# The way from each mixer into its mixture of experts: work split by token halves, products of zeros, another order of loads

**Profiler page.** One profiled execution on the slowest core, in us unless ns is written; L12 is line 12 of the kernel. 1 busy time (PEld: TensorE's weight loads), 2 busy tenths in 40 slices (PEclk: granted clock), 3 DMA queues, 4 the chain that ended last, 5 costly groups with the idle time before them and its releaser, 6 DMA issues.

```text
span 1377.7 us, 19818 instructions
## 1 busy us (share of the span) xinstructions
PE 1159.3 (84%) x8288; PEld 643.0 (47%) x8288; DVE 371.0 (27%) x932; ACT 266.4 (19%) x485; POOL 20.7 (2%) x28
## 2 busy tenths in 40 slices
PE   6898697998868888786999999979897877868887
PEld 3575544444423343332687776454443433423343
DVE  2446623111101011110556653241110111101011
ACT  2224212101111011110233444021110101101010
POOL 0012100000000000000000000000000000000000
PEclk9999897999999999999999999979999999999999
DMA  9720093899999999999952235626999999999997
GB/s 394 287 79 0 29 399 122 363 428 428 429 428 428 430 428 428 429 429 427 426 230 90 98 119 206 231 112 234 429 428 430 428 428 429 430 426 429 430 427 323
DMA packets 32438, 453.57 MB, mean 329 GB/s; under 512 B 3600, under 2 KB 3728, under 8 KB 5008
## 3 DMA queue, kind: packets, MB, share of 16 engines
q1 hardware_dynamic: 32256, 452.51, 78.6%
q10 hardware_dynamic: 144, 0.52, 0.1%
HBM read 451.97 MB, written 1.05 MB: 329 GB/s over the span
## 4 chain that ended last, share of the span: by engine, by line
PE 51%; DMA 36%; DVE 8%; ACT 2%; issue 2%; SPq 2%; POOL 0%; DVEq 0%
DMA ring<-in_moe_units 35%; PE bank L710 9%; PE bank L630 8%; PE bank L660 8%; PE bank L610 5%; PE bank L412 4%; PE bank L650 4%; PE bank L824 4%; PE bank L558 2%; DVE xT L1455 2%; SPq L337 1%; PE bank L420 1%; PE bank L781 1%; PE bank L586 1%; PE bank L768 1%
## 5 line engine op out<-in xcount | busy, mean ns | idle before, releaser
L630 PE MATMUL bank<-ring,xT 128*32 128x256 f32 x3584 | 235.1, 403 | 69.9 <-DMA ring<-in_moe_units 57.0
L660 PE MATMUL bank<-hT,pgT 128*128 128x512 f32 x512 | 244.8, 622 | 0.0
L630 PEld LDWEIGHTS bank<-ring,xT 128*32 128x32 f32 x3584 | 113.4, 111 | 200.9 <-DMA ring<-in_moe_units 101.0
L660 PEld LDWEIGHTS bank<-hT,pgT 128*128 128x128 f32 x512 | 96.0, 198 | 138.1 <-issue 121.3
L1460 DVE TENSOR_TENSOR he<-sg,bank 128x128 f32<-128x128 f32 x64 | 18.4, 288 | 418.4 <-ACT sg L1009 418.4
L710 PE MATMUL bank<-h,ring 128*128 128x256 f32 x576 | 130.4, 382 | 0.0
L710 PEld LDWEIGHTS bank<-h,ring 128*128 128x128 f32 x576 | 107.3, 190 | 18.6 <-issue 5.1
L1015 ACT ACTIVATE hT<-bank 128x512 f32<-128x512 f32 x64 | 38.2, 598 | 307.4 <-PE bank L650 307.4
L650 PE MATMUL bank<-ring,heT 128*32 128x512 f32 x512 | 66.1, 636 | 21.7 <-DMA ring<-in_moe_units 13.1
L1009 ACT ACTIVATE sg<-bank 128x128 f32<-128x128 f32 x64 | 17.8, 278 | 334.3 <-PE bank L630 334.3
L610 PEld LDWEIGHTS bank<-sel,xn 128*128 128x128 f32 x512 | 64.0, 200 | 21.4 <-issue 13.7
(11 more groups left out here) (293 smaller groups left out, 959.8 us busy)
## 6 DMA issues: line engine op xcount, KB each, us to landing
ring<-in_moe_units SPq DMA_DIRECT2D x144, 2048.0 KB, 26.8
extra<-in_moe_units SPq DMA_DIRECT2D x48, 2048.0 KB, 33.9
ring<-in_od_in_units SPq DMA_DIRECT2D x10, 2048.0 KB, 26.8
ring<-in_ev_in_units SPq DMA_DIRECT2D x6, 2048.0 KB, 24.1
ring<-in_od_out_units SPq DMA_DIRECT2D x4, 2048.0 KB, 7.8
ring<-in_ev_out_units SPq DMA_DIRECT2D x2, 2048.0 KB, 14.5
x<-in_x SPq DMA_DIRECT2D x2, 512.0 KB, 5.7
out<-x SPq DMA_DIRECT2D x4, 256.0 KB, 2.1
```

The costliest lines, as they stand in the source:

```text
L630: last = mm(bank[4 + e % 2][32 * j:32 * j + 32, 0:256], xT[:, 4 * part + k, CAP * e:CAP * e + CAP], w[:, k, :, 256 * (j // 2) + j % 2:256 ...
L660: last = mm(bank[2 * t + h][:, :], pgT[:, e, t, :], ys[:, e % 2, 512 * h:512 * h + 512], start=False, stop=closed)
```

**Old kernel.**

| what | value |
|---|---|
| time, median of 3 | 1381.04 us (1380.85 to 1381.04) |
| the profiled execution's own time | 1379.72 us |
| its span | 1377.7 us |
| PE busy | 1159.3 us (84%) |
| DVE busy | 371.0 us (27%) |
| ACT busy | 266.4 us (19%) |
| DMA read and written | 453.57 MB, mean 329 GB/s |
| chain that ended last | PE 51%, DMA 36%, DVE 8% |

**Reference program.**

```python
def hier_moe(h, wg, bg, we, be, w1, w3, w2):      # h = rmsnorm(x, ffn_norm[layer])
    gprob = softmax(t @ wg + bg); gval, gidx = top_k(gprob, 1)
    elog = (t @ we + be).reshape(T, 4, 8)[..., the chosen group]
    eprob = softmax(elog); ev, ei = top_k(eprob, 2); ev = ev / sum(ev)
    gate = one_hot(8 * gidx + ei) * gval * ev, summed over the two
    for e in range(32):
        y += gate[:, e:e+1] * ((silu(t @ w1[e]) * (t @ w3[e])) @ w2[e])
```

**Modification.**

- The loads: `FIRST` has another order, and other units share places: (2,2) of a step lies where (0,1) was, and (3,0) where (0,2) was. Later steps load in the order `LATER` instead of the order of use.
- x is transposed by token halves into two banks each; the copies out of the banks no longer multiply by the norm's gain, which is multiplied into the router's weights once, early in layer 0. The squares are summed on ScalarE, and the inverse root is taken on VectorE alone.
- `turnover` multiplies zeros on TensorE: 9 products before the first transposes of the kernel, 9 after the router's scores, 11 after the ranks.
- The first step stands ahead of the loop; its `sel` and `pg` are made on VectorE from the ranks and gates themselves, before the number of rounds is known, and no longer from GpSimd's tables.

```diff
-FIRST = [(0, 0), (0, 1), (1, 0), (0, 2), (1, 2), (1, 1), (2, 2), (3, 0), (3, 1), (3, 2), (2, 0), (2, 1)]
-SHARED = {(0, 0): (2, 0), (0, 1): (2, 1), (2, 0): (0, 0), (2, 1): (0, 1)}
+FIRST = [(0, 0), (0, 1), (0, 2), (1, 0), (1, 1), (1, 2), (2, 0), (2, 1), (3, 1), (3, 2), (2, 2), (3, 0)]
+LATER = [(0, 0), (1, 0), (1, 1), (0, 1), (1, 2), (0, 2), (2, 0), (2, 1), (2, 2), (3, 0), (3, 1), (3, 2)]
+PLACES = {(0, 0): 0, (0, 1): 1, (2, 2): 1, (0, 2): 2, (3, 0): 2, (2, 0): 3, (2, 1): 4, (3, 1): 5, (3, 2): 6,
+          (1, 0): RING, (1, 1): RING + 1, (1, 2): RING + 2}
+SHARED = {(0, 1): (2, 2), (2, 2): (0, 1), (0, 2): (3, 0), (3, 0): (0, 2)}
+SECOND = ((2, 2), (3, 0))
...
                 with sp.Fori(0, last_step) as i:
-                    for e in range(GROUP):
-                        for part in range(3):
-                            if (e, part) in SHARED and e >= 2:
+                    for e, part in LATER:
+                        if (e, part) in SECOND:
                             sp.wait_ge(used[layer], (i + 1) * STEP_UNITS + finished(*SHARED[e, part]))
...
+            def turnover(b, n):
+                for _ in range(n):
+                    mm(bank[b][:, :], zero_b[:, 0:P], zero_b, start=True, stop=True)
...
+            def raw_transposes(n):
+                for t in range(NT):
+                    pe.wait_ge(x_new, HT_NEW[n] + 2 * t + 2)
+                    for k in range(KT):
+                        last = tr(bank[HT_BANK[n] + 2 * t + k // 4][:, P * (k % 4):P * (k % 4) + P], x[:, t, P * k:P * k + P], ident)
+                        if k % 4 == 3:
+                            last.then_inc(hT_ps, 1)
...
             def moe(layer, n):                       # TensorE
-                norm_transposes(n)
-                hT_ready(n)
-                pe.wait_ge(in_sm, 16)
+                raw_transposes(n)
+                pe.wait_ge(wr_ok, 1)
                 for t in range(NT):
                     for k in range(KT):
+                        if k % 4 == 0:
+                            pe.wait_ge((hT_v, hT_a)[k // 4], 2 + 2 * n + t + 1)
...
+                turnover(7, 9)
                 pe.wait_ge(rt_sel, layer + 1)
...
                 last.then_inc(rk_ps, 1)
-                pe.wait_ge(rt_ok, layer + 1)
-                last_step = pe.value_load(...)
+                turnover(7, 11)
...
-                with pe.Fori(0, last_step) as i:
+                step(0, False)
+                pe.wait_ge(rt_ok, layer + 1)
+                last_step = pe.value_load(...)
+                with pe.Fori(1, last_step) as i:
...
             def moe(layer, n):                       # ScalarE
-                norm_take(n, V_FFN + 8 * layer)
-                norm_root_both(n)
+                for t in range(NT):
+                    act.wait_ge(x_new, HT_NEW[n] + 2 * t + 2)
+                    fn(xn[:, t, :], x[:, t, :], ACT.Square, accum_out=st[:, t:t + 1]).then_inc(sq_ok, 1)
+                    act.wait_ge(hT_ps, 4 * n + 2 * t + 2)
+                    fn(hT[:, 4:8, P * t:P * t + P], bank[HT_BANK[n] + 2 * t + 1][:, :]..., ACT.Copy).then_inc(hT_a, 1)
...
             def moe(layer, n):                       # VectorE
-                norm_take(n, V_FFN + 8 * layer)
-                norm(n, 1)
-                newton(st[:, 8:10], st[:, 6:8], st[:, 2:4], st[:, 10:12], (rms_ok, 1))
+                for t in range(NT):
+                    dve.wait_ge(hT_ps, 4 * n + 2 * t + 1)
+                    v_.tensor_copy(hT[:, 0:4, P * t:P * t + P], bank[HT_BANK[n] + 2 * t][:, :]...).then_inc(hT_v, 1)
+                dve.wait_ge(sq_ok, HT_SQ[n] + 2)
+                ch.link(ts(st[:, 2:4], st[:, 0:2], 1.0 / D, EPS, ALU.mult, ALU.add))
+                root(8, 6, 2, 10, 2, (rms_ok, 1))
...
                 stt(rk, bank[5][:, 0:64]..., 1.0, s32[:, 0, :, :], ALU.add, ALU.mult).then_inc(ga_ok, 1)
+                for t in range(NT):
+                    ins = stt(sel[:, 4 * t:4 * t + 4, :], bc(rk[:, t, 0:GROUP]...), 1.0, bc(iota...), ALU.subtract, ALU.is_equal)
+                ins.then_inc(m["s_ok"], 1)
+                ch.put(v_.tensor_reduce(rr[:, 0:1], bank[5][:, 64:96], AX.X, ALU.max))
+                for t in range(NT):
+                    ins = tt(pg[:, t, :, :, :], bc(sel...), bc(s32[:, 2, t, 0:GROUP]...), ALU.mult)
+                ins.then_inc(m["pg_ok"], 1)
...
+                step(0)
+                nr = dve.value_load(rounds[0:1, layer:layer + 1], min_val=1, max_val=ROUNDS)
+                with dve.Fori(1, nr * NGROUPS) as i:
```

More of the change, by code:

```diff
@@ L40 @@
 ORDER = [(e, part) for e in range(GROUP) for part in range(3)]
-FIRST = [(0, 0), (0, 1), (1, 0), (0, 2), (1, 2), (1, 1), (2, 2), (3, 0), (3, 1), (3, 2), (2, 0), (2, 1)]
-PLACES = {(0, 0): 0, (2, 0): 0, (0, 1): 1, (2, 1): 1, (1, 0): 2, (2, 2): 3, (3, 0): 4, (3, 1): 5, (3, 2): 6,
-          (0, 2): RING, (1, 2): RING + 1, (1, 1): RING + 2}
-SHARED = {(0, 0): (2, 0), (0, 1): (2, 1), (2, 0): (0, 0), (2, 1): (0, 1)}
+FIRST = [(0, 0), (0, 1), (0, 2), (1, 0), (1, 1), (1, 2), (2, 0), (2, 1), (3, 1), (3, 2), (2, 2), (3, 0)]
[4 more added lines that the diff above has]
+SECOND = ((2, 2), (3, 0))
 C_ID, C_M3, C_STRICT, C_ADM, C_CS, C_IOTA, C_THR = 0, 128, 512, 640, 1152, 1280, 1312
@@ L85 @@
 HT_BANK = (4, 4, 0)
+HT_SQ = (0, 2, 6)
+HT_NEW = (0, 0, 20)
 SSD_AT = [(4, 1), (4, 3), (5, 1), (5, 3), (6, 0), (6, 2), (6, 3), (7, 0), (7, 2), (7, 3), (8, 0), (8, 2), (8, 3), (9, 0), (9, 2), (9, 3)]
@@ L258, in build @@
         sq_ok, rms_ok = sem("sq_ok"), sem("rms_ok")
-        x_new = sem("x_new")
+        zero_ok = sem("zero_ok")
+        x_new, wr_ok = sem("x_new"), sem("wr_ok")
         dch, ach, pch = sem("dch"), sem("ach"), sem("pch")
@@ L321, in moe_full @@
             both = (e, part) in SHARED
-            return 16 * (before + 1 + (both and e >= 2)), 32 if both else 16
+            return 16 * (before + 1 + ((e, part) in SECOND)), 32 if both else 16
         block = ctx.enter_context(nc.Block())
@@ L348, in _ @@
                     elif layer == 1:
-                        sp.wait_ge(used[0], last_step * STEP_UNITS + finished(*((2, 0), (2, 1), (1, 0), (2, 2), (3, 0), (3, 1), (3, 2))[v]))
+                        sp.wait_ge(used[0], last_step * STEP_UNITS + finished(*((0, 0), (2, 2), (3, 0), (2, 0), (2, 1), (3, 1), (3, 2))[v]))
                     mix_unit(layer, v)
@@ L365, in _ @@
                 with sp.Fori(0, last_step) as i:
-                    for e in range(GROUP):
-                        for part in range(3):
[L369 to L373, removed]
+                    for e, part in LATER:
+                        if (e, part) in SECOND:
+                            sp.wait_ge(used[layer], (i + 1) * STEP_UNITS + finished(*SHARED[e, part]))
+                        else:
+                            sp.wait_ge(used[layer], i * STEP_UNITS + finished(*SHARED.get((e, part), (e, part))))
+                        moe_unit(layer, e, part, ((i + 1) % NGROUPS) * GROUP + e)
             for h in range(2):
@@ L384, in _, with norm_transposes @@
             mm, tr = nc.tensor.matmul, nc.tensor.transpose
+            def turnover(b, n):
+                for _ in range(n):
+                    mm(bank[b][:, :], zero_b[:, 0:P], zero_b, start=True, stop=True)
             def loaded(layer, unit):
                 pe.wait_ge(full[layer][slot_of(layer, unit)], full_at(layer, unit))
-            def norm_transposes(n):
+            def norm_transposes():
                 for t in range(NT):
[L392 to L396, removed]
+                    pe.wait_ge(xn_ok, t + 1)
                     for k in range(KT):
                         c0 = 256 * (k % 2) + P * t
-                        last = tr(bank[HT_BANK[n] + k // 2][:, c0:c0 + P], src[:, t, P * k:P * k + P], ident)
+                        last = tr(bank[4 + k // 2][:, c0:c0 + P], xn[:, t, P * k:P * k + P], ident)
                         if t == 1 and k % 2:
                             last.then_inc(hT_ps, 1)
-            def hT_ready(n):
-                pe.wait_ge(hT_v, 4 * n + 4)
-                pe.wait_ge(hT_a, 4 * n + 4)
+            def raw_transposes(n):
[5 more added lines that the diff above has]
+                            last.then_inc(hT_ps, 1)
             def rows_product(layer, unit, n, banks):
@@ L433, in _ @@
             pe.wait_ge(in_con, 16)
-            norm_transposes(0)
-            hT_ready(0)
+            pe.wait_ge(zero_ok, 1)
+            pe.wait_ge(in_x[0], 16)
+            turnover(0, 9)
+            norm_transposes()
+            pe.wait_ge(hT_v, 4)
+            pe.wait_ge(hT_a, 4)
             for u in range(4):
@@ L600, in moe @@
                 last.then_inc(rk_ps, 1)
-                pe.wait_ge(rt_ok, layer + 1)
-                last_step = pe.value_load(rounds[0:1, 2 + layer:3 + layer], min_val=NGROUPS - 1, max_val=ROUNDS * NGROUPS - 1)
+                turnover(7, 11)
                 pe.wait_ge(xn_ok, 2 * n + 2)
@@ L678, in step @@
                     scatter(3)
```

(89 more changed lines are left out.)

**Forecast.** It took DMA as the bound from 250 us to the first mixture's end. Earlier stream starts, 11.5 us at the first transition and the second alike, gave 23 less 2 for later ends: 21 us, so 1360 us, range 1350 to 1370.

**After the run.** Change in run time: -1.4%.

The kernel takes 1361.01 us with the change (1360.59 to 1361.73) against 1380.94 us for the kernel before beside it: 19.9 us less, a ratio of 0.9859 with a 95% interval of 0.9845 to 0.9873. The profiled execution took 1361.73 us, its span is 1359.4 us, 18.3 us shorter than before.

What follows compares the result with a forecast made beforehand.

Steps and rivals of the forecast that it cites:

- the pause in the stream: DMA before 250 us: only two loads could follow the first uses; the next shared place was freed by (2,0).
- The transition shorter by 6.1 us: First transition: router, tables and count of rounds, and gather gain together 6.1 us; the second was counted alike.
- router 2.8: Transition: the router starts on one half while the other arrives, no longer waiting for the squares; estimated 2.8 us.
- selection tables and count of rounds 2.5: Ranks to gather: 3.0 us of counting rounds and tables become two small vector operations, 0.5 us; gain 2.5 us.
- gather 0.8: Transition's gather: 3.79 us at half clock, 2 at full, but VectorE frees itself only after about 3; gain 0.8.
- Full clock in the transition: Gather at full clock would take 2 us, not 3.79; VectorE's counting of rounds limits the gain to 0.8.
- loads out of the order of use: End of each mixture: PE finishes about 1 us later behind the last load, 2 us off the sum.
- the sum: Whole kernel: 23 us gained less 2 lost at the mixtures' ends, 21 us.
- The way to the other side: In-order queue: (0,1) waits until (2,2) is used, losing 4.9 us in each of 14 steps, 69 us; slower given 0.05.
- The place that the sixth load takes: Next step's (0,1) starts some 26 us after the second up product; its place is left after about 23.
- the two stream starts: After each transition: first stream starts near 225.1 us, 11.5 us earlier in effect; the second counted alike.

**Why the prediction was right, and where it was not.**

The forecast was 1360 us in a range of 1350 to 1370; 1361.0 us was measured. The main cause is the one it named: in the mixtures the DMA is the bound, and the stream of weights resumes earlier after each transition. In the first transition an unbroken stream would have to begin at 236.6 us before and at 223.8 us after, 12.8 us earlier, and from then on it moves 425 to 432 GB/s.

- **That the pause in the stream came from the shared places: right.** With the old places and order put back into the changed kernel, and nothing else, the DMA moved 377, 43 and 431 GB/s in three stretches of 10 us, a hole of about 9 us, and the kernel took 1366.2 us. With the new places and order alone put into the kernel before, no hole was left and it went from 1381.0 to 1376.1 us.
- **The transition shorter by 6.1 us, as router 2.8, selection tables and count of rounds 2.5, gather 0.8: right in sum.** Measured in the first, from the mixer's last product to the first up product, were 5.9 us, as 2.7, 1.9 and 1.3. The tables gave less mainly because the two small operations that build the selection took 0.91 us where 0.5 had been put down. The second transition, counted alike, gave 6.6 us. With the old loads put back alone the shorter transitions and the faster first mixer kept 14.8 us of the gain.
- **Full clock in the transition: right, and worth little there, as forecast.** The granted clock between 210 and 220 us was 1.00, before 0.50. Without the zeros it was 0.54 and the gather took 3.75 us in place of 2.02, but the first transition grew by 0.9 us only: VectorE's count of rounds stands on the path beside the gather, and the router was 0.3 us shorter in that trace.
- **The step that failed: loads out of the order of use cost about 1 us behind each mixture's last load.** The term was under-sized, since the forecast put it down to the order alone and allowed nothing for a slower clock. From the stream's start to the end of the last scatter passed 428.6 us before and 432.1 after in the first mixture, 428.8 and 432.0 in the second: 3.6 and 3.1 us (rounded after subtracting), 6.7 in sum and not 2. In the trace the first down product behind the wait for its load takes 3.64 us in place of 1.92, and the up products after it 4.57 in place of 3.84: 2.4 us of the 3.6. In the second mixture they take 3.64 and 4.09: 2.0 of the 3.1. What is left, 1.1 and 1.2 us, is the forecast's 1 us. With the new order put into the kernel before, and with the zeros left out of the change, the ends lost 2.8 to 4.2 us, and 1.1 to 1.4 us is again what the slow products do not account for. With the old places and order put back into the changed kernel 428.9 us passed in the first mixture, 0.3 us more than before. The Trainium skill, "TensorE: Matmul & The Clock Gate", section "HAM oscillation — how this bites in real kernels", describes a kernel whose TensorE slows down in each wait for DMA; the end of the mixtures here agrees, with a clock of 0.50 behind the wait. That a clock kept up there would bring the 4.4 us back is not shown: a run that loaded in the order of use from the third step on, so that TensorE was fed evenly, got back only 0.9 us in the first mixture and 1.4 in the second; there the last products themselves ran slowly (3.34 and 3.08 us in place of 1.92).
- **Not in the sum: the first mixer.** It ended 1.5 us earlier. Its first 96 products took 31.29 us in place of 33.02 behind the nine products of zeros at the kernel's start, although they began 0.9 us later; without any zeros they took 33.64 us and the mixer ended 2.1 us later than with them. These products account for 0.8 us of the 1.5 and for 1.1 of the 2.1; where the rest arose was not followed.
- **The way to the other side, a queue blocked one unit's time in each step (1429 us): did not happen.** From 240 us to the end of the first mixture the stream moved 425 to 432 GB/s in each stretch of 20 us. The place that the sixth load takes was left 22.9 us after the second up product, as forecast (about 23), and so before its turn came.

So by the two traces the span shrank by 18.3 us where the sum said 21: 4.7 us more were lost at the ends than forecast, and 1.5 us in the mixer and 0.5 us in the two stream starts were gained beside it. The medians of several executions differ by 19.9 us. That the forecast came within 1 us of the measured time is therefore partly luck: the loss at the ends that it missed was made up in part by the gain in the mixer that it missed too, and the medians lie 1.6 us further apart than the spans.

**What to carry to other kernels.**

Where a stream of weights is the bound, look for the stretch in which its rate falls and ask which place the next load in the queue waits for; pair places so that what is used first frees them, and what is used last takes them. A stage before the stream counts in full if the stream's next load waits for its result. And an order that is good for the queue can be bad for the consumer: it collects the work behind one late load, and the end pays for it: here 3.6 and 3.1 us, of which 2.4 and 2.0 went with a slower clock.

**What the runs showed of the hardware.**

- TensorE's clock fell also in the middle of the loop bound by DMA: between waits of 4.19 and 4.96 us for loads the granted clock of the changed kernel was 0.50 (1.2 GHz) from 490 to 500 us, and the stream kept 436 GB/s. In the last step of the mixture it was 0.50 between 610 and 620 us, and the same down product took 3.64 us there and 1.92 us at 1.00. In the loop the slow stretch leaves the stream as it is; in the last step it is on the path.
- In the second transition of the changed kernel ScalarE holds a longer piece of the chain than in the first, where only its Exp of 0.27 us stands on it: making the normalised x takes 4.19 us, and behind it a load of the function table of 1.28 us precedes the Exp. The Trainium skill, "ScalarE activation tables: per-element evaluation and per-set limits", section "What a function is on this engine", puts a change of table set at 1283 ns, and the trace agrees. The lines of the chain:

```profile
903.09 4.19 ACT xn L1012 x2
907.29 1.28 ACT L1015
908.59 0.27 ACT arg L1015
```

  In the kernel before, that Exp had no table load ahead of it. Its last argument is written by 907.95 us here, so about 0.6 us of the load is a new wait, read from the trace alone; it was not tried by itself.
